# Eight front weight buffers, row copies ordered ahead of splits, and eight modulation slots as raw fp32 on TensorE

## What was changed

Four more modulation slots join WHOLE. Front slots 4 to 34 go round eight buffers instead of four: the four new ones (SPARE) lie in the half of xx that is written only in the third and fourth round, and LATE_BUFFERS gives the buffer of each slot. The token loads are four DMAs of 1 MB in place of eight of 0.5 MB. ScalarE's copy of the first round's rows and VectorE's first operand are put ahead of the splits that stood before them (BEHIND_ROWS, BEHIND_OPERAND), and the hi and rest parts of the operand, and the root of the norm, move to other units. ScalarE waits in rounds three and four until the spare buffers there are free.

```diff
--- before.py
+++ after.py
@@ -93,7 +93,7 @@
                   ("gate", 11), ("gate", 12), ("gate", 13)):
         UNITS += modulation_of(SUMMED[_b:_b + 1])
         _b += len(SUMMED[_b:_b + 1])
-WHOLE = [MODS[0][4], MODS[0][6], MODS[1][0], MODS[1][2]]
+WHOLE = [MODS[0][4], MODS[0][6], MODS[1][0], MODS[1][2], MODS[1][4], MODS[2][0], MODS[3][0], MODS[3][3]]
 SPLITS = [(kind, k, half) for kind, k, half in UNITS if not (kind == "mod" and k in SUMMED + WHOLE)]
 HALF = {e: n for n, e in enumerate(SPLITS)}
 NSUM = len(SUMMED)
@@ -103,12 +103,25 @@
 AT = {e: n for n, e in enumerate(FRONT)}
 UNIT = {e: n for n, e in enumerate(UNITS)}
 ENDS = [UNIT["mod", m[-1], 1] for m in MODS[:4]]
-TURNED = [u + (2 if UNITS[u + 1][0] == "mod" else 1) for u in ENDS]
+TURNED = [u + (2 if UNITS[u + 1][0] == "mod" and r else 1) for r, u in enumerate(ENDS)]
 NORMED_AT = [UNIT["mod", MODS[0][4], 1], UNIT["key4", 0, 0], UNIT["key4", 1, 0], UNIT["lr_key", 0, 0]]
-SUMS_AT, SQUARES_AT, NORM_AT = (7, 7), (1, 2, 3, 3), 7
+HI_AT = [u + 2 * (r in (1, 2)) for r, u in enumerate(TURNED)]
+REST_AT = [u + 1 + 3 * (r in (1, 2)) for r, u in enumerate(TURNED)]
+SUMS_AT, SQUARES_AT, NORM_AT = (7, 7), (1, 2, 3, 3), 5
+BEHIND_ROWS = range(UNIT["mod", MODS[0][5], 0], ENDS[0])
+BEHIND_OPERAND = range(UNIT["mod", MODS[0][7], 0], TURNED[0])
 HALVES, WIDE = 4, (HALF[UNITS[ENDS[0]]] + 5, HALF["key", 5, 0])
 BUFFER = [n % (2 * HALVES) if WIDE[0] <= n < WIDE[1] else n % HALVES for n in range(len(SPLITS))]
 FREED = [max([m for m in range(n) if BUFFER[m] == BUFFER[n]], default=HALF[UNITS[ENDS[0]]] + 1 if n >= HALVES else -1) for n in range(len(SPLITS))]
+ALIGNED = FIRST_USE.index(("key4", 2))
+LATE_BUFFERS = {8: 0, 9: 1, 10: 2, 11: 3, 12: 4, 13: 5, 14: 0, 15: 6, 16: 7, 17: 1, 18: 2, 19: 3, 20: 4, 21: 5, 22: 6, 23: 0, 24: 7,
+                25: 1, 26: 2, 27: 3, 28: 6, 29: 0, 30: 7, 31: 1, 32: 2, 33: 6, 34: 7}
+HOLDS = [t if t < 8 else LATE_BUFFERS[t] if t < ALIGNED else t % RING for t in range(len(FIRST_USE))]
+HELD = [max([m for m in range(t) if HOLDS[m] == HOLDS[t]], default=None) for t in range(len(FIRST_USE))]
+FILL = [16 * HOLDS[:t + 1].count(HOLDS[t]) for t in range(len(FIRST_USE))]
+FILLED = [HOLDS.count(r) - (len(FIRST_USE) - UNSPLIT + (r - len(FIRST_USE) + UNSPLIT) % RING) // RING for r in range(RING)]
+assert UNSPLIT % RING == 0
+LAST_IN = [max(t for t in range(len(FIRST_USE)) if HOLDS[t] == 4 + n) for n in range(4)]
 NEXT_GATE = {n - 1: k for n, (kind, k) in enumerate(FRONT) if kind == "gate"}
 GROUP_ENDS = [AT["mod", u] for u in SUMMED[3::4]]
 
@@ -278,6 +291,8 @@
         xx = wk("xx", 4 * KD * T, 0, F32R)
         xh, xl = xx[:, 0:2 * KD * T], xx[:, 2 * KD * T:4 * KD * T]
         xf = wk("xf", 2 * KD * T, 64)
+        spare = [wk(f"spare{i}", 8 * KB, 32 * i) for i in range(2)]
+        SPARE = [spare[n % 2][:, :].rearrange("p (s q c) -> p s q c", s=2, c=SLOT // 2)[:, :, 2 + n // 2, :] for n in range(4)]
         sq = [wk("sq0", KD * T, 96), wk("sq1", KD * T, 112)]
         rsx = wk("rsx", 2 * T, 128)
         ssqx = wk("ssqx", 2 * T, 130)
@@ -411,6 +426,7 @@
         PS = [ctx.enter_context(nc.psum_tensor(f"ps{i}", [P, 512], F32)) for i in range(8)]
 
         raw_loaded = [sem(f"raw_loaded{i}") for i in range(RING)]
+        spare_loaded = [sem(f"spare_loaded{i}") for i in range(4)]
         hi_ready, lo_ready = sem("hi_ready"), sem("lo_ready")
         halves_used = sem("halves_used")
         evacuated = sem("evacuated")
@@ -477,6 +493,17 @@
 
             return BASE[phase] + RING * i + r
 
+        def front_loaded(t):
+
+            return (raw_loaded + spare_loaded)[HOLDS[t]]
+
+        def front_raw(t, first, n):
+
+            if HOLDS[t] < RING:
+                return RAW[HOLDS[t]][:, first:first + n]
+            half = SLOT // 2
+            return SPARE[HOLDS[t] - RING][:, first // half, first % half:first % half + n]
+
         block = ctx.enter_context(nc.Block())
 
 
@@ -484,9 +511,11 @@
         def _(sp):
             def load(t, r, kind, k):
 
-                words = RAW[r][:, :]
+                words = RAW[r][:, :] if r < RING else SPARE[r - RING]
                 if kind == "mod":
                     stored = A["weights"][k if k < EARLY else MOD_AT + k]
+                    if r >= RING:
+                        stored = stored.rearrange("p (s c) -> p s c", s=2)
                 elif kind == "key4":
                     w = place("key", 0)
                     words = words.rearrange("p (a c) -> p a c", c=512)
@@ -515,23 +544,23 @@
                     stored = A["weights"][w:w + 4, :, 512 * (k // 8):512 * (k // 8 + 1)].rearrange("a p c -> p a c")
                 else:
                     stored = A["weights"][place(kind, k)]
-                if t >= RING:
-                    held = FIRST_USE[t - RING] if t - RING < len(FRONT) else None
+                before = HELD[t] if t < len(FRONT) else t - RING
+                if before is not None:
+                    held = FIRST_USE[before] if before < len(FRONT) else None
                     if held and held[0] == "mod" and held[1] in SUMMED:
                         sp.wait_ge(sem("mod_summed"), 4 * SUMMED.index(held[1]) + 4)
                     elif held and held[0] == "mod" and held[1] in WHOLE:
                         sp.wait_ge(sem("whole_used"), WHOLE.index(held[1]) + 1)
                     else:
                         sp.wait_ge(lo_ready, HALF[(*held, 1)] + 1 if held else 2 * (t - UNSPLIT - RING) + 2)
-                sp.dma_start(words, stored).then_inc(raw_loaded[r], 16)
+                sp.dma_start(words, stored).then_inc((raw_loaded + spare_loaded)[r], 16)
 
             for t in range(RING):
                 load(t, t, *FIRST_USE[t])
-            for s in range(2):
-                for q in range(4):
-                    sp.dma_start(xs(xf, s, q), A["xt"][:, (s * KD + 4 * q) * T:(s * KD + 4 * q + 4) * T]).then_inc(sem(f"x_loaded{4 * s + q}"), 16)
+            for n in range(4):
+                sp.dma_start(blk(xf, 8 * n, 8), A["xt"][:, 8 * n * T:8 * (n + 1) * T]).then_inc(sem(f"x_loaded{n}"), 16)
             for t in range(RING, len(FIRST_USE)):
-                load(t, t % RING, *FIRST_USE[t])
+                load(t, HOLDS[t], *FIRST_USE[t])
             for name, count, _ in PHASES:
                 for k in range(count):
                     load(UNSPLIT + BASE[name] + k, (BASE[name] + k) % RING, name, k)
@@ -552,7 +581,7 @@
                 if isinstance(i, int):
                     p += RING * i
                     i = 0
-                act.wait_ge(raw_loaded[p % RING], 16 * (i + (p + UNSPLIT) // RING + 1))
+                act.wait_ge(raw_loaded[p % RING], 16 * (i + p // RING + FILLED[p % RING] + 1))
                 for h in halves:
                     c = slice(h * SLOT // 2, (h + 1) * SLOT // 2)
                     act.wait_ge(halves_used, 2 * t + h - 3)
@@ -576,11 +605,11 @@
                 if (kind, k, h) not in HALF:
                     return
                 t = FIRST_USE.index((kind, k))
-                act.wait_ge(raw_loaded[t % RING], 16 * (t // RING + 1))
+                act.wait_ge(front_loaded(t), FILL[t])
                 n = HALF[kind, k, h]
                 if FREED[n] >= 0:
                     act.wait_ge(halves_used, FREED[n] + 1)
-                act.activation(half_of(HI, n), RAW[t % RING][:, h * SLOT // 2:(h + 1) * SLOT // 2], ACT.Copy).then_inc(hi_ready, 1)
+                act.activation(half_of(HI, n), front_raw(t, h * SLOT // 2, SLOT // 2), ACT.Copy).then_inc(hi_ready, 1)
 
             def value_out(k, tt):
 
@@ -603,14 +632,16 @@
             act.activation(csil[:, :], v("c2", 0, 2 * KD), ACT.Silu).then_inc(sem("c_act"), 1)
             def x_squares(n):
 
+                act.wait_ge(sem(f"x_loaded{n}"), 16)
                 for m in (2 * n, 2 * n + 1):
                     s, q = m // 4, m % 4
-                    act.wait_ge(sem(f"x_loaded{m}"), 16)
                     act.activation(blk(sq[s], 4 * q, 4), xs(xf, s, q), ACT.Square).then_inc(sem("squares_ready"), 1)
 
             def operand_hi(r):
 
                 act.wait_ge(sem("gains_made"), r + 1)
+                if r >= 2:
+                    act.wait_ge(lo_ready, HALF[(*FIRST_USE[LAST_IN[2 * r - 4]], 1)] + 1)
                 for b in range(4 * r, 4 * r + 4):
                     ins = act.activation(blk(xf, b), blk(xf, b), ACT.Identity, scale=amod[:, b:b + 1], bias=mods[:, 2 * b:2 * b + 1])
                 ins.then_inc(sem("n2_gained"), 1)
@@ -621,7 +652,7 @@
                         act.wait_ge(sem("n2_gained"), r + 1)
                     act.activation(xs(xh, s, r), xs(xf, s, r), ACT.Copy).then_inc(sem("operand_hi"), 1)
 
-            for u in range(4):
+            for u in range(units_through(HALVES - 1)):
                 front_split(u)
             for u, (kind, k, half) in enumerate(UNITS):
                 n = AT[kind, k]
@@ -635,13 +666,14 @@
                     for tt in range(3):
```

(28 more changed lines are left out.)

## What the kernel has to compute

```python
c_act = jax.nn.silu(c); cc_act = jax.nn.silu(c_ctx)
mod = (c_act @ w_mod + b_mod)[:, None, :]        # w_mod is 2048 x 12288: 96 slots of 1 MB
mod_c = (cc_act @ w_mod + b_mod)[None, None, :]
sh1, sc1, gt1, sh2, sc2, gt2 = jnp.split(mod, 6, axis=-1)
csh1, csc1, cgt1, csh2, csc2, cgt2 = jnp.split(mod_c, 6, axis=-1)
h = rmsnorm(x, g_norm1) * (1 + sc1) + sh1
hc = rmsnorm(ctx, g_norm1) * (1 + csc1) + csh1
z = h @ w_in                                     # and hc @ w_in: keys, values, queries, gates
```

## Baseline

| what | before |
| --- | --- |
| median of 3 runs | 2692.56 us |
| lowest, highest | 2689.8, 2695.74 us |
| the profiled execution: its time, its span | 2691.86 us, 2690.1 us |
| TensorE (PE) busy in the span | 2628.8 us, 98% |
| VectorE (DVE) busy | 2045.5 us, 76% |
| ScalarE (ACT) busy | 1376.5 us, 51% |
| mean granted TensorE clock | 0.991 |
| HBM read over the span | 526.46 MB, 196 GB/s |

### Profiler output for the unedited kernel

How to read it: one execution, slowest core, us unless ns; L and a number is a source line. 1 busy time by engine, 2 the same in 40 slices (tenths; PEclk the granted TensorE clock), 3 DMA queues, 4 the chain that set the end, 5 groups by cost and what they waited for, 6 DMA issues and landing times.

```text
span 2690.1 us, 39828 instructions
## 1 busy us (share of the span) xinstructions
PE 2628.8 (98%) x15006; PEld 2274.3 (85%) x15006; DVE 2045.5 (76%) x3139; ACT 1376.5 (51%) x2021; POOL 0.2 (0%) x4
## 2 busy tenths in 40 slices
PE   6999999999999999999999999999999999999999
PEld 2678788888888888888888888888888898988888
DVE  6867797968988888889655877777755898657577
ACT  5633524445555555554444544445544655676564
POOL 0000000000000000000000000000000000000000
PEclk8999999999999999999999999999999999999999
DMA  8867576432745555558655455555555454543543
GB/s 323 304 259 276 225 282 234 172 118 87 288 157 187 188 188 189 190 189 290 204 190 189 183 188 188 189 191 189 191 190 193 158 185 177 188 144 120 179 160 141
DMA packets 113163, 530.27 MB, mean 197 GB/s; under 512 B 8288, under 2 KB 8832, under 8 KB 62992
## 3 DMA queue, kind: packets, MB, share of 16 engines
q1 hardware_dynamic: 109360, 507.54, 52.4%
q10 hardware_dynamic: 3680, 21.05, 2.1%
HBM read 526.46 MB, written 2.10 MB: 196 GB/s over the span
## 4 chain that ended last, share of the span: by engine, by line
PE 70%; DVE 7%; ACT 4%; issue 1%; ACTq 0%; DVEq 0%
PE ps L2196 41%; PE ps L2197 21%; DVE lo L1226 3%; ACT hi L559 1%; PE ps L2187 1%; PE ps L2189 1%; PE ps L2188 1%; PE ps L2462 1%; PE ps L2630 1%; ACT p L1178 0%; DVE R L1925 0%; DVE O L1923 0%; PE ps L2616 0%; PE ps L2478 0%; PE ps L2481 0%
## 5 line engine op out<-in xcount | busy, mean ns | idle before, releaser
L1226 DVE TENSOR_TENSOR lo<-raw,hi 128x1024 fp32r<-128x1024 f32 x700 | 827.9, 1221 | 397.7 <-ACT hi L559 397.4
L559 ACT ACTIVATE hi<-raw 128x1024 fp32r<-128x1024 f32 x700 | 709.0, 1055 | 641.0 <-PE ps L2197 610.0
L2196 PE MATMUL ps<-x,hi 128*128 128x512 f32 x1376 | 330.6, 392 | 2.4 <-DVE x L1718 2.4
L2196 PEld LDWEIGHTS ps<-x,hi 128*128 128x128 f32 x1376 | 253.6, 189 | 52.3 <-issue 2.8
L583 ACT ACTIVATE hi<-raw 128x1024 fp32r<-128x1024 f32 x130 | 134.9, 1055 | 255.9 <-PE ps L2186 76.7
L2196 PE MATMUL ps<-y,hi 128*128 128x512 f32 x1024 | 252.5, 394 | 0.8 <-DVE y L1634 0.6
L2196 PE MATMUL ps<-xp,hi 128*128 128x512 f32 x1024 | 244.9, 391 | 1.0 <-ACT hi L559 1.0
L2196 PEld LDWEIGHTS ps<-xp,hi 128*128 128x128 f32 x1024 | 188.1, 188 | 37.9 <-ACT hi L559 1.4
L2196 PEld LDWEIGHTS ps<-y,hi 128*128 128x128 f32 x1024 | 187.1, 190 | 36.5 <-issue 0.8
L1291 DVE TENSOR_TENSOR lo<-raw,hi 128x1024 fp32r<-128x1024 f32 x130 | 156.2, 1221 | 75.6 <-ACT hi L583 75.1
L2197 PEld LDWEIGHTS ps<-x,lo 128*128 128x128 f32 x1376 | 177.5, 192 | 7.0
(11 more groups left out here) (408 smaller groups left out, 4384.7 us busy)
## 6 DMA issues: line engine op xcount, KB each, us to landing
raw<-in_weights SPq DMA_DIRECT2D x475, 1024.0 KB, 4.8
wlast<-in_weights ACTq DMA_DIRECT2D x16, 1024.0 KB, 5.7
xf<-in_xt SPq DMA_DIRECT2D x8, 512.0 KB, 17.0
raw<-in_weights SPq DMA_DIRECT2D x4, 768.0 KB, 4.3
R<-in_xt ACTq DMA_DIRECT2D x1, 2048.0 KB, 7.3
out<-R SPq DMA_DIRECT2D x1, 1024.0 KB, 8.7
maskn<-in_maskn ACTq DMA_DIRECT2D x1, 512.0 KB, 3.5
ptr<-in_pt ACTq DMA_DIRECT2D x2, 256.0 KB, 4.4
```

Source lines behind the costliest of these rows:

```text
L559: act.activation(HI[p % PAIR][:, c], RAW[p % RING][:, c], ACT.Copy).then_inc(hi_ready, 1)
L1226: dve.tensor_tensor(LO[p % PAIR][:, c], RAW[p % RING][:, c], HI[p % PAIR][:, c].bitcast(F32), ALU.subtract).then_inc(lo_ready, 1)
L2196: return pe.matmul(o, h, pair[:, :, k, :], start=start, stop=False, **kw)
```

## Forecast, written ahead of the run

From 100 us TensorE is busy nearly all the time, so how early the front gets there and TensorE's work set the end. Gains less raw products, 3 + 4 + 3 + 3 - 5 = 8 us, gave 2685 us (2677 to 2693).

## Measured

New time over old: 1.0019, so close to no change.

| what | before | after |
| --- | --- | --- |
| median | 2691.01 us (12 runs) | 2696.03 us (12 runs) |
| ratio, 95% interval | | 1.0019 (1.0011 to 1.0027) |
| the profiled execution: its time, its span | 2691.86, 2690.1 us | 2696.98, 2695.2 us |
| TensorE busy in the span | 2628.8 us | 2633.7 us |
| VectorE busy | 2045.5 us | 2036.6 us |

The kernel became slower by 0.19%. By these medians the change costs 4.4 us.

A forecast was written before the change was run, and what follows sets the result against it.

The forecast's parts named there:

- the price of the four further raw slots: Four more raw slots on TensorE cost 4 x 1.6 = 6.4 us, partly hidden in waits before 100 us; about 5 us counted.
- the row copy's 3 us: Between 60 and 100 us, ScalarE's row copy ahead of the splits gives back most of TensorE's 3.4 us wait: 3 us.
- the earlier wait's 3 us: The wait ahead of the stretch shown, where loads also stop for full buffers, may give 3 us.
- The 4 us for loads: Eight buffers keep loads at 354 GB/s in place of 279 from 80 to 100 us: 1.5 MB more, about 4 us.
- 3 us for the clock: Less waiting before 100 us lifts the granted clock there and just behind, from 0.94 and 0.89: some 3 us.
- The sentence on a slower kernel: Loads near DMA rate, buffers give 1 us, row copy nothing, all raw products paid: 2697 us; slower by over 0.2%: 0.10.

## Afterwards

### Why the prediction was wrong

The prediction said 2685 us (2677 to 2693) and faster; the kernel took 2696.0 us and became slower by 0.19% (0.11 to 0.27%). The step that failed is the price of the four further raw slots: the sum charged them 5 us of TensorE time, part of it hidden in waits, and nothing for the buffers that they hold. The main cause of the measured outcome is the four further raw slots, by two costs. First, a raw fp32 slot takes TensorE 3.54 us and a split one 1.93 us, and all four were paid in full: 6.65 us between two kernels without a late load, of which one has the four slots raw (and two buffer entries exchanged) and the other has them split; both have the same single wait of TensorE, 3.5 us. Second, a buffer with a split slot is free as soon as VectorE has taken the rest, well ahead of TensorE, but a buffer with a raw slot is free only when TensorE itself has multiplied it. The last load of the fourth round took the buffer of raw slot mod 15 and went out at 134 us. With that load in another buffer it went out by 118 us, the turn of the fourth round's rows came 7.3 us sooner (4.3 us of waits, and 2.6 us of half clock behind them), and the kernel took 2690.2 us. With the four further raw slots taken back and all else kept it took 2682.5 us, ratio 0.9969 (0.9957 to 0.9982).

Point by point, counted in one trace of each kernel from the end of the first raw slot to the fourth turn (a turn is where TensorE turns the sums of a round; a key group is the 48 products of a set of key slots with the operand):

- What the buffers and the orders give was forecast as 3 + 4 + 3 + 3 = 13 us (row copy, loads, clock, an earlier wait). With the four old raw slots alone they gave 7.5 us in the trace and 8.1 us by the medians, so these terms were too large by about 5 us together.
- Up to the first key group they gave 6.7 us. That is near the row copy's 3 us and the earlier wait's 3 us, but by luck in part. The row copy's wait of 3.4 us went; it stands at 49 to 53 us, and not between 60 and 100 us, where the prediction put it. An earlier wait that got shorter there is not: up to 44 us TensorE waited 17.5 us for rests before and 18.6 us with the new buffers. The other half is a wait of 1.4 us for a rest, up to 65 us, that went too, and the granted clock, 0.94 over this part before and 1.00 with the buffers, which on 30 us is about 1.8 us.
- The row copy ahead of the splits gave nothing alone (ratio 1.0002): its wait came back as 3.6 and 1.5 us further on. Which of the buffers, the other orders and the larger token loads it needs beside it was not parted by a run.
- The 4 us for loads and 3 us for the clock, both read from 80 to 120 us, came to 0.7 us: from the first key group to the second the same kernel gained 1.5 us, and in the second it lost 0.8. The waits for rests there went away (4.1 us before), but a wait of 3.5 us for the operand took their place, with half clock behind it: the second key group took 13.7 us, where it takes 11.1 at full clock and took 12.9 before. VectorE's rest of the operand stands behind splits there; one unit earlier the wait was 2.3 us, and the clock stayed full in the trace.
- The raw products were set at 5 us "partly hidden in waits". They were not hidden: once the waits are gone, TensorE sets the time of this stretch, and its added work counts in full; 6.65 us were paid, 1.65 more than the term.
- The step that turned the sign is one the sum put at nothing: whose progress frees a raw slot's buffer. It cost 7.3 us; with the two buffer entries exchanged the way to the fourth turn was 0.85 us shorter than in the kernel before, and the medians were the same (ratio 1.0003).
- The sentence on a slower kernel named the raw products in full, 1 us from the buffers, and 2697 us. The raw products were right. The rest was not: the buffers and orders gave 7.5 us and not 1, and the loads were not near the DMA rate but idle, at 137 and 110 GB/s from 100 to 140 us, for want of a free buffer. That its 2697 us lies next to the measured time is luck: a gain and a cost that it did not have, 7.5 and 7.3 us, nearly cancel.

The sum as measured, against the kernel before: 7.5 us gained, 6.65 us paid for products, 7.3 us for the late load, so 6.45 us more to the fourth turn, the 6.4 of the two traces. (The parts are differences in the same traces, so that they add up proves nothing by itself.) The two profiled spans differ by 5.1 us, as the start was 1.55 us shorter in the trace of the kernel after; the medians differ by 4.4.

In the Trainium skill, FP8 and Floating Point Precision, section TensorE Precision Notes, a true fp32 product is given as four passes through the array, and the reduced form as a read truncated to 22 bits, without a number of passes. If the reduced form is taken as one pass and as the fp32r of the split, an estimate from that section is that a raw slot takes twice as long as a split one, which has two products. The trace has 3.54 to 1.93 us, a factor of 1.83, so it agrees roughly.

### What to carry to other kernels

When a stage is moved from one engine to another, ask who frees its buffer now. A slot that the last engine of the chain reads directly holds its buffer for the whole lead that the others had built up, and in one queue of loads everything behind it waits as well. Put such slots into buffers whose next load isn't wanted soon: changing two entries of a table was worth 7.3 us of front here, 5.2 us between the medians. It is not the length of a queue's wait that says what it costs: SyncE waited 16.3 us for one raw slot and 18.3 us for the next, and only behind the second did TensorE wait. And when buffers and orders take away the waits of the engine that sets the time, work added to it is no longer hidden, so the two must not be counted as if the waits were still there.

### What the runs showed that I had not expected

Four further raw slots in the kernel before, with its four buffers, cost 25.5 us, of which 6.6 are products. The rest came through a chain of three queues: the row copy behind a split (18.7 us of waits in three rounds, against 3.4 us in one before), the split behind a load, the load behind TensorE.

A wait of 2 or 3 us can cost more than its length. Behind the wait of 2.31 us that ends at 145 us the first 18 products of the key group took 6.1 us in place of 4.2 in the kernel without it, at a granted clock of 0.83 over the stretch from 140 to 160 us against 1.00. It need not: behind the wait of 2.03 us just before it, and behind the operand wait of 2.33 us with the rest of the operand one unit earlier, the products stayed at 0.40 us. The Trainium skill, TensorE: Matmul & The Clock Gate, section Part 1: The HAM clock gate, names the levels 1.2 and 2.4 GHz. The granted clock of 0.50 from 145.0 to 150.6 us and of 1.00 from there to 160 us agrees with two levels, and so do products that start 0.43 us apart at the one and 0.23 us apart at the other.
